# Two buffers for rotations and squares, a new order of loads and casts at the start, and of the last tile

## The diff under test

The order of the loads on SyncE's queue: x of tiles 2 and 3 goes out between the pieces of the q and k weights, x of tile 4 before the sk and sv weights, x of tile 5 before the retention gate's. The last piece of the second gate's weights lands in another slot, and so the four pieces of w_out wait for the first gate's casts alone. Rotation and squares of the first four tiles alternate between two sets of buffers (the second set is the space of mT, which is free then). The v projection has a PSUM bank for each of the four tiles, and goes through its chunks for all four, with transposes between. Casts move: v's first halves from ScalarE to VectorE, those of the second gate behind the first exponentials of the loop, on ScalarE as on GpSimd. Scaling x of tile 5 moves from ScalarE to GpSimd. A helper `keep_busy` issues matmuls whose results nobody reads: 10 in the front, 8 in front of the last tile's transposes. In the last tile the normalization and the mix come before the residual of the tile before.

```diff
...
-ACT_X = 6
+ACT_X = 5
...
 N_FRONT = len(W_FRONT)
-LATE_SLOTS = (0, 1, 2, 3, 4, 5, 6, 0, 1, 2, 3, 0)
+LATE_SLOTS = (0, 1, 2, 3, 4, 5, 6, 9, 0, 1, 2, 3)
...
 def first_half_by(n):
-    return "act" if PIECES[n][:2] in ((0, C_SQ), (0, C_V), (0, C_SG)) else "dve"
+    return "act" if PIECES[n][:2] in ((0, C_SQ), (0, C_SG)) else "dve"
...
         mT = [sb(f"mT{i}", [128, 8, 128], BF16) for i in range(2)]
+        mT_f32 = [m[:, :, :].rearrange("p c n -> p (c n)").bitcast(F32) for m in mT]
+        rot_a, rot_b = [t1[:, :], mT_f32[0]], [t2[:, :], mT_f32[1]]
+        sq_q, sq_k = [sqj[:, 0:512], mT_f32[0]], [sqj[:, 512:640], mT_f32[1][:, 0:128]]
         gate_r, gate_s = gates[:, 0:512], gates[:, 512:1024]
...
         P_QK = [bank[0], bank[1], bank[2], bank[7]]
-        P_V = [bank[3], bank[4], bank[3], bank[4]]
+        P_V = [bank[3], bank[4], bank[5], bank[6]]
         P_SQ = [bank[5], bank[6], bank[0], bank[1]]
...
         B_E = [bank[5], bank[6]]
-        T_X = [bank_bf(i) for i in (3, 4, 3, 4, 2)]
+        T_X = [bank_bf(i) for i in (3, 4, 3, 4, 7)]
         T_QK = [bank_bf(i) for i in (3, 4, 3, 4)]
-        T_QN = [bank_bf(i) for i in (5, 6, 0, 1)]
+        T_QN = [bank_bf(i) for i in (2, 2, 0, 1)]
...
         def halves(tile):
-            return tile[:, :].rearrange("p (h f d) -> p h f d", h=8, f=2)
+            return tile.rearrange("p (h f d) -> p h f d", h=8, f=2)
+        def spare(f):
+            return f % 2 if f < LEAD else 0
...
+            def load_piece(n):
+                matrix, c0, cols, first, chunks = PIECES[n]
+                before = [m for m in range(n) if piece_slot(m) == piece_slot(n)]
+                if before:
+                    wait_cast(sp, before[-1], PIECES[before[-1]][4] // 2 - 1)
+                    wait_cast(sp, before[-1], PIECES[before[-1]][4] - 1)
+                src = (wout_d if matrix else win_d).rearrange("(c p) n -> p c n", p=128)
+                sp.dma_start(out=wslot[piece_slot(n)][:, :].rearrange("p (c n) -> p c n", c=chunks),
+                             in_=src[:, first:first + chunks, c0:c0 + cols]).then_inc(dw[piece_slot(n)], 16)
             def load_w(matrix, c0):
                 for n in pieces_of(matrix, c0):
-                    _, _, cols, first, chunks = PIECES[n]
-                    before = [m for m in range(n) if piece_slot(m) == piece_slot(n)]
-                    if before:
-                        wait_cast(sp, before[-1], PIECES[before[-1]][4] // 2 - 1)
-                        wait_cast(sp, before[-1], PIECES[before[-1]][4] - 1)
-                    src = (wout_d if matrix else win_d).rearrange("(c p) n -> p c n", p=128)
-                    sp.dma_start(out=wslot[piece_slot(n)][:, :].rearrange("p (c n) -> p c n", c=chunks),
-                                 in_=src[:, first:first + chunks, c0:c0 + cols]).then_inc(dw[piece_slot(n)], 16)
+                    load_piece(n)
...
             load_x(1)
-            load_w(0, C_QK)
+            qk = pieces_of(0, C_QK)
+            load_piece(qk[0])
             load_x(2)
+            load_piece(qk[1])
+            load_piece(qk[2])
+            load_x(3)
             load_rot(0)
-            load_x(3)
+            load_piece(qk[3])
             load_rot(1)
...
             load_rot(3)
+            load_x(4)
             load_w(0, C_SKV)
             load_w(0, C_V)
-            load_x(4)
+            load_x(5)
             load_w(0, C_RG)
             load_rot(4)
-            load_x(5)
             load_w(0, C_SG)
             turn_x(LEAD + 1)
+            load_w(1, 0)
             load_x(6)
-            load_w(1, 0)
+            load_w(1, 512)
             load_xr(0)
             load_rot(5)
-            load_w(1, 512)
             for t in range(NT):
...
                 if t == LEAD:
-                    pe.wait_ge(v_kn, 4)
-                    pe.wait_ge(a_vx, 2)
+                    pe.wait_ge(v_rot, 4)
                 for c in range(8):
...
-            def project_tiles(tiles, banks, c0, n, done):
+            def project_tiles(tiles, banks, c0, n, chunks, done):
...
                     wait_xT(pe, f)
-                for c in range(8):
+                for c in chunks:
                     last = [m for m in pieces_of(0, c0) if PIECES[m][3] <= c][-1]
...
+            def keep_busy(out, n):
+                for i in range(n):
+                    pe.matmul(out[:, :], ident[:, :], w_in_bf[:, 0, 0:512], start=True, stop=True)
...
             def proj_skv(f):
-                if f < LEAD:
-                    pe.wait_ge(v_rot, 3 + f // 2)
+                if f == 0:
+                    pe.wait_ge(v_rot, 3)
+                if f == 2:
+                    pe.wait_ge(v_xT, 2 * LEAD + 2)
                 if f >= LEAD:
...
             def proj_rg(t):
                 if t == 0:
-                    pe.wait_ge(v_xT, 2 * LEAD + 2)
+                    pe.wait_ge(a_qnT, 2)
                 if 0 < t <= TAIL:
...
             def proj_sg(t):
                 if t == 0:
-                    pe.wait_ge(a_vb, 3)
+                    pe.wait_ge(a_vb, 1)
                 if 0 < t <= TAIL:
...
             def transpose_qn(f):
-                pe.wait_ge(v_qn, f + 1)
-                pe.wait_ge(v_kn, 2 * f + 2)
+                if f < 2:
+                    pe.wait_ge(v_qn, 2)
+                    pe.wait_ge(v_kn, 4)
+                    pe.wait_ge(a_vx, 2)
+                if f == 1:
+                    pe.wait_ge(a_qnT, 1)
+                if f > 1:
+                    pe.wait_ge(v_qn, f + 1)
+                    pe.wait_ge(v_kn, 2 * f + 2)
                 for p in range(5):
...
             def scores_cur(t):
                 wait_qnT(pe, t)
                 if t == 0:
-                    pe.wait_ge(a_qnT, 2)
                     pe.wait_ge(a_vb, LEAD)
...
             def ret_state(t):
                 pe.wait_ge(a_vb, t + 1)
                 if t == 0:
-                    pe.wait_ge(a_qnT, 1)
+                    pe.wait_ge(a_vb, 3)
                 if 0 < t < TAIL:
...
                     pe.wait_ge(a_gs, t + 2)
-                if first and t + 1 == NT:
-                    pe.wait_ge(v_sT, 2 * NT)
                 for c in chunks:
...
+            wait_cast(pe, 0, 0)
+            keep_busy(P_QK[3], 1)
             transpose_x(1)
-            project_tiles([0, 1], P_QK, C_QK, 512, p_qk)
+            keep_busy(P_QK[3], 2)
+            project_tiles([0, 1], P_QK, C_QK, 512, range(0, 6), p_qk)
             transpose_x(2)
-            proj_qk(2)
+            keep_busy(P_QK[3], 2)
+            project_tiles([2], P_QK, C_QK, 512, range(0, 6), p_qk)
+            keep_busy(P_QK[3], 2)
+            project_tiles([0, 1, 2], P_QK, C_QK, 512, range(6, 8), p_qk)
             transpose_x(3)
+            keep_busy(P_QK[3], 3)
             proj_qk(3)
+            pe.wait_ge(a_e, 2)
+            pe.wait_ge(v_rot, 2)
+            project_tiles([0, 1, 2, 3], P_SQ, C_SQ, 512, range(0, 4), p_sq)
             transpose_qk(0)
             transpose_qk(1)
-            pe.wait_ge(a_e, 2)
-            pe.wait_ge(v_rot, 2)
-            project_tiles([0, 1, 2, 3], P_SQ, C_SQ, 512, p_sq)
+            project_tiles([0, 1, 2, 3], P_SQ, C_SQ, 512, range(4, 8), p_sq)
             transpose_qk(2)
             transpose_qk(3)
+            transpose_x(LEAD)
             for f in range(LEAD):
                 proj_skv(f)
-            pe.wait_ge(a_qkT, 4)
-            project_tiles([0, 1], P_V, C_V, 512, p_v)
+            pe.wait_ge(a_qkT, LEAD)
+            project_tiles([0, 1], P_V, C_V, 512, range(0, 4), p_v)
             transpose_qn(0)
+            pe.wait_ge(v_qn, 2)
+            project_tiles([2, 3], P_V, C_V, 512, range(0, 4), p_v)
             transpose_qn(1)
-            pe.wait_ge(a_vb, 2)
-            project_tiles([2, 3], P_V, C_V, 512, p_v)
+            project_tiles([0, 1, 2, 3], P_V, C_V, 512, range(4, 6), p_v)
             transpose_qn(2)
+            project_tiles([0, 1, 2, 3], P_V, C_V, 512, range(6, 8), p_v)
             transpose_qn(3)
-            transpose_x(LEAD)
             for t in range(TAIL):
...
+            pe.wait_ge(v_sT, 2 * NT)
+            keep_busy(L_END[0], 5)
             transpose_mixed(0)
+            keep_busy(L_END[0], 3)
             transpose_mixed(1)
...
             def square_q(f):
                 act.wait_ge(p_sq, f + 1)
-                if f > 0:
-                    act.wait_ge(v_redq, f)
-                act.activation(sqj[:, 0:512], b_sq(f)[:, :], AF.Square).then_inc(a_sqq, 1)
+                if f == 1:
+                    act.wait_ge(g_qkr, 2 * LEAD)
+                if f > 1:
+                    act.wait_ge(v_redq, f - 1 if f < LEAD else f)
+                act.activation(sq_q[spare(f)], b_sq(f)[:, :], AF.Square).then_inc(a_sqq, 1)
             def square_k(f):
                 wait_skv(act, f)
-                if f > 0:
-                    act.wait_ge(v_redk, f)
-                act.activation(sqj[:, 512:640], b_skv(f)[:, 0:128], AF.Square).then_inc(a_sqk, 1)
```

(136 more changed lines are left out.)

## What the kernel has to compute

```python
h = rms_norm(x, norm_w)                                  # x: (8, 2048, 1024) float32
rq, rk, rv, rg, sq, sk, sv, sg = split(h @ w_in)         # widths 256 256 512 512 512 128 128 512
rq, rk = rotary(rq), rotary(rk)                          # 4 heads of 64
ro = retention(rq, rk, rv)                               # chunks of 128, a running state, per-head decay
ro = group_norm(ro) * ret_norm_w * silu(rg)
q, k = rms_norm(sq) * q_norm_w, rms_norm(sk) * k_norm_w  # 8 query heads, 2 key heads of 64
so = window_softmax(q, k, sv, bias, sinks) * silu(sg)    # window 128, so this block and the one before
return x + concat(ro, so) @ w_out
```

## Baseline

| what | value |
|---|---|
| time, median of 3 runs | 302.16 us (302.13 to 333.76) |
| profiled execution, its own time | 301.48 us |
| its span, slowest core | 299.9 us |
| TensorE (PE) busy, share of the span | 265.4 us, 88% |
| ScalarE (ACT), VectorE (DVE), GpSimd (POOL) busy | 198.0, 177.0, 173.3 us |
| PE busy in 10-80 us | 54.74 of 70 us (DMA engines 97% to 103% busy in each 10 us) |
| PE busy in 80-100 us | 18.46 of 20 us |
| PE busy in 100-200 us | 100.00 of 100 us, granted clock 1.00 |
| PE busy in 290-300 us | 5.96 us, granted clock 0.77 |

### Its profile

How to read it: one execution, slowest core, us unless ns; L and a number is a source line. 1 busy time by engine, 2 the same in 40 slices (tenths; PEclk the granted TensorE clock), 3 DMA queues, 4 the chain that set the end, 5 groups by cost and what they waited for, 6 DMA issues and landing times.

```text
span 299.9 us, 7066 instructions; the slowest of 8 cores (296.1 to 299.9 us)
## 1 busy us (share of the span) xinstructions
PE 265.4 (88%) x1734; PEld 130.2 (43%) x1734; DVE 177.0 (59%) x543; ACT 198.0 (66%) x385; POOL 173.3 (58%) x194
## 2 busy tenths in 40 slices
PE   0766979787798999999999999999999997998975
PEld 0623445434253545454545454545454543344431
DVE  0544555526597575758484847584848485575651
ACT  1936348985857767676767676868566689487730
POOL 2126664434893939393938484857574747767830
PEclk9997989999999999999999999999999999899997
DMA  6999999999999776776797865797461525234521
GB/s 166 280 334 311 301 319 327 242 168 278 293 139 250 200 166 205 142 224 129 200 159 175 182 173 171 159 199 157 124 162 57 161 55 160 59 123 120 150 86 70
DMA packets 62983, 55.30 MB, mean 184 GB/s; under 512 B 44288, under 2 KB 46432, under 8 KB 62944
## 3 DMA queue, kind: packets, MB, share of 16 engines
q1 hardware_dynamic: 61888, 53.80, 68.7%
q0 software_dynamic: 1056, 1.05, 2.3%
HBM read 37.14 MB, written 8.39 MB: 152 GB/s over the span
## 4 chain that ended last, share of the span: by engine, by line
PE 65%; DMA 8%; ACT 7%; issue 7%; DVE 6%; POOL 3%; SPq 1%; POOLq 0%; ACTq 0%; DVEq 0%
PE p_b L471 38%; PE p_b L683 16%; DMA s_xs<-x 5%; DMA s_st<-w_in 3%; POOL s_Pbf L1247 3%; PE p_b L551 3%; PE p_b L483 2%; ACT s_w_in_bf L767 1%; PE p_b L636 1%; ACT s_Pff L866 1%; DVE s_w_out_bf L980 1%; PE p_b L639 1%; PE p_b L588 1%; DVE s_ys L1065 1%; PE p_b L602 1%
## 5 line engine op out<-in xcount | busy, mean ns | idle before, releaser
L471 PE MATMUL p_b<-s_w_in_bf,s_xT 128*128 128x512 bf16 (+1 forms) x688 | 150.2, 365 | 6.6 <-DVE s_xT L985 3.1
L471 PEld LDWEIGHTS p_b<-s_w_in_bf,s_xT 128*128 128x128 bf16 x688 | 63.5, 99 | 68.4 <-issue 15.3
L683 PE MATMUL p_b<-s_w_out_bf,s_mT 128*128 128x512 bf16 x256 | 61.4, 395 | 0.2 <-DMA s_mT<-s_mixed 0.2
L1247 POOL TENSOR_TENSOR s_Pbf<-s_Pff,s_EBc 128x512 bf16<-128x512 f32 x32 | 39.9, 1269 | 24.7 <-ACT s_Pff L866 24.6
L1256 POOL TENSOR_TENSOR s_mixed<-s_ys,s_gates 128x512 bf16<-128x512 f32 x16 | 20.3, 1267 | 44.5 <-ACT s_gates L846 40.3
L866 ACT ACTIVATE s_Pff<-p_b,s_mtmp 128x512 f32<-128x512 f32 x54 | 35.4, 686 | 11.6 <-POOL s_Pbf L1247 11.4
L683 PEld LDWEIGHTS p_b<-s_w_out_bf,s_mT 128*128 128x128 bf16 x256 | 25.3, 101 | 33.0 <-issue 6.6
L1032 DVE TENSOR_TENSOR s_sT<-p_b,s_par 128x256 bf16<-128x256 f32 x32 | 12.1, 419 | 31.9 <-PE p_b L588 31.9
L1095 DVE TENSOR_TENSOR s_xr<-p_b,s_xr 128x512 f32<-128x512 f32 x32 | 22.0, 689 | 14.0 <-PE p_b L683 13.4
L1247 POOL TENSOR_TENSOR s_Pbf<-s_Pff,s_EBp 128x512 bf16<-128x512 f32 x22 | 27.8, 1284 | 0.0
L866 ACT ACT_TABLE_LOAD x11 | 14.1, 1283 | 20.1 <-PE p_b L551 20.0
(11 more groups left out here) (107 smaller groups left out, 376.4 us busy)
## 6 DMA issues: line engine op xcount, KB each, us to landing
s_xs<-x SPq DMA_DIRECT2D x16, 512.0 KB, 5.6
s_xr<-x SPq DMA_DIRECT2D x16, 512.0 KB, 5.8
out<-s_xr SPq DMA_DIRECT2D x32, 256.0 KB, 2.5
s_st<-w_in SPq DMA_DIRECT2D x9, 512.0 KB, 14.0
s_rt<-rope SPq DMA_DIRECT2D x16, 256.0 KB, 6.4
s_xr<-w_in SPq DMA_DIRECT2D x6, 512.0 KB, 15.4
s_w_out_bf<-w_in SPq DMA_DIRECT2D x4, 512.0 KB, 12.2
s_st<-w_out SPq DMA_DIRECT2D x4, 512.0 KB, 10.0
```

The lines of the kernel that those rows point to most:

```text
L471: ins = pe.matmul(out[:, 0:n], xT[t % NXT][:, c, :], w_in_bf[:, c, c0:c0 + n], start=c == 0, stop=c == 7)
L683: ins = pe.matmul(b_out(t)[hf][:, :], mT[t % 2][:, c, :], w_out_bf[:, c, hf * 512:(hf + 1) * 512], start=first and c == chunks[0], stop=la ...
L1247: pool.tensor_tensor(Pbf[2 * g + which][:, :], p_buffer(t, which, g), EB[:, g * 4:(g + 1) * 4, :].rearrange("p h i -> p (h i)"), ALU.mult) ...
```

## On the chip

New time over old: 0.9925, so faster.

| | before | changed |
|---|---|---|
| time, median over all runs of the comparison | 302.5 us | 300.4 us |
| ratio to before, 95% interval | | 0.9925 (0.9897 to 0.9954) |
| span of the profiled execution, slowest core | 299.9 us | 298.5 us |
| PE busy in 10-80 us | 54.74 us | 57.69 us, of which 3.63 us are `keep_busy` |
| PE busy in 80-100 us | 18.46 us | 16.13 us |

"Loop starts" is the first projection matmul of the loop in the timeline of TensorE, "third tile" the first projection of its third turn. The change is 2.3 us faster (0.75% of 302.5), where 7 were forecast. The medians take in one execution of each kernel in which one die ran at a lower clock (333.76 and 335.58 us), and the ratio leaves these two out.

What follows compares the result with a forecast made beforehand. The prediction took TensorE to bound the kernel from 100 us on; about 5 us from the front and about 2 us from the tail brought 302.2 us to 295.2 us, range 289.5 to 301.5.

Steps and rivals of the forecast that it cites:

- whatever the front saves should reach the end: Whole kernel: TensorE is busy all of 100 to 200 us, so the front's saving, about 5 us, should shorten the total.
- the 2 us taken back for w_out: Front: 2 us deducted from its gains, because the bytes stay the same on a saturated queue and w_out must still come.
- the clock that was to be won back: Front, matmuls around the wait for x's third tile: slow clock costs 1.6 us over 16 and 1.5 us over 8.
- two terms up to the loop's start: Front: earlier x and filled waits save 3 to 5 us; earlier casts and a bank per v tile, 1 to 3 us.
- The rival named for slower: Saturated transfers hold the loop's start, 18 extra matmuls cost 7.3 us on the path: 308 us; slower by over 2%, 0.08.
- The tail: End of the kernel: earlier normalization and faster last matmuls, with eight extra matmuls costing 1.8 us, save about 2 us.
- The clock's part: Tail: the last 16 matmuls take 5.29 us and would take 3.5 us at 221 ns each.
- The 2 us of an earlier normalization: Tail: normalization, running from 287.76 us behind a residual, comes up to 2 us earlier when moved ahead.

## Afterwards

### Why the prediction was right about the front's start and wrong about the time

**The main cause.** The change starts the loop 6 us sooner by the medians of the 8 cores (52.01 against 58.09 us) and loses all of it in the loop's first two tiles, which then take 41.3 us in place of 33.7, because the DMA engines are still busy with the weights of the output projection when the loop wants its next rows of x, its rotation table and its turned tiles. SyncE's queue, from which these go out in order, is held up with them: two turns by DMA take 8.6 and 8.8 us to be issued, where they take 1.9 and 2.7 when w_out is cut to an eighth. With these weights cut to an eighth (3.5 MB fewer, and the output projection done with other weights in their place) the changed kernel took 291.6 us, 0.9655 of before, while the kernel before with the same cut took 302.2 us, 0.9989. So the gain is there, 3.3% with the tail, and 2.6% of it is masked by transfers for which the kernel before came late enough.

**The step that failed** is "whatever the front saves should reach the end", with the 2 us taken back for w_out as its price. That term was named and mis-sized: it measured 7.6 us by the medians and 9.1 us on the slowest core. TensorE was busy throughout 100 to 200 us, which is true and does not help: what lies between the front and 100 us was not bound by TensorE but by data, with DMA engines 97% busy or more in every ten microseconds from 10 to 80. There an engine that was ready sooner only waited longer.

**Half of the loss is the clock.** On the slowest core waits in the two tiles grew by 4.4 us (6.2 to 10.6), and 4.8 us more went to matmuls that ran wholly or in part at half clock behind the waits: the granted clock was 0.66 in 65 to 70 us, where it was 1.00 before, and 8 matmuls of 512 columns took 3.48 us against 1.89. The prediction counted the clock as a gain in the front and not as a price of new waits. The Trainium skill, page "TensorE: Matmul & The Clock Gate", section "Wait — 56ns, not 53.3ns?", gives 426.7 ns from start to start for 512 columns at 1.2 GHz and 215.7 ns at 2.4 GHz. The traces agree: 8 matmuls in 3.45 us are 431 ns each, and where 8 take 1.89 us and 16 take 3.61, the further 8 are 215 each.

**The gains of the front were read rightly in the main.** The 2.75 us wait for the third tile of x is gone, that tile's matmuls run at 243 ns in place of 405, and the ten extra matmuls (3.63 us of busy time) lie in waits. Of the clock that was to be won back, the 1.5 us over those matmuls were there on 3 of 8 cores only, and the matmuls ahead of the wait are not all at 221 ns: on the slowest core 12 of them take 318 each (1.2 us over), where it was 323 for 16 (1.6 us over). The forecast's two terms up to the loop's start, 3 to 5 and 1 to 3 us, add up to 4 to 8; measured were 6.1 us by the medians and 7.1 on the slowest core.

**The rival named for slower was half right.** It had the saturated transfers hold the loop's start where it was and the extra matmuls on the path. The transfers do hold something, but it is the loop's third tile (93.3 us by the medians, against 91.8), not its start; the front's extra matmuls cost nothing that shows.

**The order of the loads is not the cause.** With x of tiles 6 and 7 and the rotation table ahead of w_out the kernel took 300.2 us, 0.9952: the waits of ScalarE and VectorE for them (3.54, 2.60 and 4.18 us) vanished, and one of 6.55 us on TensorE for a turned tile appeared. Nor are the casts behind the first exponentials the cause: they stand in the same place in the kernel of 291.6 us.

**The tail** was forecast at 2 us and measured 1.1 (put alone on the kernel before, 0.9962, 0.9935 to 0.9989, which is 0.3 to 2.0 us). The clock's part was right where it applies: 5.30 us become 3.61. But 2 of the 8 cores had 3.61 us already, and the kernel before with w_out cut, which has the old tail too, had it on 7 of 8, so this gain is not there in every execution. The 2 us of an earlier normalization did not come: it starts 0.5 us earlier. The output projection of the tile before ends only at 289.2 us, and the eight extra matmuls, 1.73 us, stand behind it on the path: from the start of that projection to the last 16 matmuls it is 5.76 us where it was 6.06.

**What stays open.** The front alone, without the tail, had 0.9966 (0.9934 to 0.9999): about 1 us that survives. At the third tile of the loop the changed kernel is 1.6 us behind by the medians of one execution, so the survivor lies further on, or in the spread between executions. One place further on differs: an output projection at some 254 us, behind a wait of 1.8 us on TensorE. Its 16 matmuls take 5.1 to 5.3 us on 5 of 8 cores in the kernel before, and 3.63 us on all 8 in the changed one and on 7 with the front alone. But with w_out cut the changed kernel has 5.31 us on 3 cores, so it is not shown that the change does this. Nor is it shown which of w_out's transfers hide the gain, the four pieces on SyncE's queue or GpSimd's own two, which the change also moves (out at 61.98 us in place of 51.78, landed after 19.8 us in place of 12.0): the cut took both, and sending GpSimd's two out at 54.13 us made the kernel slower, 308.2 us.

### What to carry to other kernels

A faster start is worth nothing until the stage that follows has its data: read not only the stage that gets faster, but what the next one waits for, and whether the DMA engines have any idle time before it. To see whether a gain is masked, cut the suspected bytes in both kernels, old and new: 0.9655 against 0.9989 says at once that the new one is better and that the bytes are what hides it. New waits on TensorE cost more than their length where its clock falls behind them: 4.4 us of waits came with 4.8 us of slow clock here, though one wait of 2.78 us had full clock behind it.

### What the runs showed of the hardware that was not expected

Two transfers of 512 KB by GpSimd, issued at 54 us in place of 62, took the changed kernel from 0.9925 of before to 1.0206: in 60 to 70 us the DMA engines, busy throughout, moved 133 GB/s in place of 230. The issue of a single turn by DMA held SyncE's queue for 8.8 us in the changed kernel, and for 2.7 us with w_out cut to an eighth. And the clock of the last matmuls differs from core to core and run to run with the same code: 5.30 us on 6 of 8 cores in the kernel before, on 1 of 8 with w_out cut, on 3 of 8 in the changed kernel without its tail.
